# Router logits of a mixture-of-experts layer: high and low parts of the weights in one stationary operand, their logits added on VectorE

**Trace summary.** One profiled execution on the slowest core, in us unless ns is written; L12 is line 12 of the kernel. 1 busy time (PEld: TensorE's weight loads), 2 busy tenths in 40 slices (PEclk: granted clock), 3 DMA queues, 4 the chain that ended last, 5 costly groups with the idle time before them and its releaser, 6 DMA issues.

```text
span 1556.6 us, 26915 instructions
## 1 busy us (share of the span) xinstructions
PE 1464.2 (94%) x9518; PEld 1267.7 (81%) x9519; DVE 908.9 (58%) x1816; ACT 565.6 (36%) x929; POOL 507.9 (33%) x319
## 2 busy tenths in 40 slices
PE   4899999999999999999999999999999999999980
PEld 3787777888887877789989988898889999999980
DVE  6627853222225547955657777776777656666656
ACT  3426652211114012333343444344434333333434
POOL 2981150000000330224435545555555322222220
PEclk9999999999999999999999999999999999999995
DMA  8230011111115133698999999999999999999976
GB/s 297 96 108 28 15 35 41 55 41 54 47 48 216 29 142 144 235 295 257 270 281 299 320 327 310 305 313 327 316 303 316 358 365 380 373 375 376 372 243 229
DMA packets 113100, 347.95 MB, mean 224 GB/s; under 512 B 10001, under 2 KB 49455, under 8 KB 96647
## 3 DMA queue, kind: packets, MB, share of 16 engines
q1 hardware_dynamic: 87847, 261.50, 44.3%
q0 software_dynamic: 25184, 85.51, 22.1%
HBM read 286.94 MB, written 59.51 MB: 223 GB/s over the span
## 4 chain that ended last, share of the span: by engine, by line
PE 81%; DVE 8%; DMA 6%; ACT 2%; issue 2%; POOL 0%; SPq 0%; DVEq 0%; POOLq 0%; ACTq 0%
PE bank L1033 30%; PE bank L766 21%; PE bank L1074 10%; PE bank L922 5%; PE bank L1070 4%; DMA W<-in_w_exp_up_dram 4%; PE bank L1018 3%; PE bank L808 3%; DMA xg<-x_rows,gidx 1%; PE bank L1013 1%; ACT S_sb L1175 1%; DVE S_sb L1486 1%; DMA acc_rows<-ysb,sidx 1%; DVE small L1489 1%; PE bank L981 1%
## 5 line engine op out<-in xcount | busy, mean ns | idle before, releaser
L1033 PE MATMUL bank<-xgT,W 128*128 128x148 f32 (+2 forms) x4096 | 514.3, 286 | 3.8 <-DMA W<-in_w_exp_up_dram 2.4
L1033 PEld LDWEIGHTS bank<-xgT,W 128*128 128x128 f32 x4096 | 502.2, 191 | 4.4 <-issue 4.2
L705 POOL DMA_INDIRECT acc_rows<-ysb,sidx x100 | 203.6, 2036 | 456.5 <-DVE ysb L1820 203.9
L766 PE MATMUL bank<-XT,u_hi 128*128 128x512 f32 x768 | 238.5, 392 | 6.9 <-DVE XT L1427 4.2
L1855 DVE TENSOR_TENSOR wd_lo<-W,wd_hi 128x2048 fp32r<-128x2048 f32 x64 | 145.4, 2272 | 54.5 <-ACT wd_hi L1329 54.5
L766 PEld LDWEIGHTS bank<-XT,u_hi 128*128 128x128 f32 x768 | 144.3, 189 | 37.8 <-DVE XT L1427 4.9
L1422 DVE TENSOR_TENSOR u_lo<-u_raw,u_hi 128x1024 fp32r<-128x1024 f32 x38 | 56.4, 1490 | 166.1 <-ACT u_hi L1138 166.0
L677 POOL DMA_INDIRECT xg<-x_rows,gidx x77 | 120.0, 1559 | 101.6 <-DVE gidx L1712 73.0
L1329 ACT ACTIVATE wd_hi<-W 128x2048 fp32r<-128x2048 f32 x64 | 122.3, 1910 | 83.3 <-DMA W<-in_w_exp_down_dram 81.0
L766 PE MATMUL bank<-XT,u_lo 128*128 128x512 f32 x384 | 150.0, 391 | 0.0
L1332 ACT ACTIVATE sig<-bank 128x296 f32<-128x296 f32 (+2 forms) x64 | 26.1, 407 | 282.2 <-PE bank L1033 282.2
(11 more groups left out here) (307 smaller groups left out, 2337.5 us busy)
## 6 DMA issues: line engine op xcount, KB each, us to landing
W<-in_w_exp_gate_dram SPq DMA_DIRECT2D x64, 1024.0 KB, 7.8
W<-in_w_exp_up_dram SPq DMA_DIRECT2D x64, 1024.0 KB, 10.5
W<-in_w_exp_down_dram SPq DMA_DIRECT2D x64, 1024.0 KB, 13.7
u_raw<-in_w_in_dram SPq DMA_DIRECT2D x26, 512.0 KB, 4.1
xin<-in_x_dram SPq DMA_DIRECT2D x8, 512.0 KB, 3.7
x_part<-in_x_dram SPq DMA_DIRECT2D x8, 512.0 KB, 9.7
x_rows<-x_part POOLq DMA_DIRECT2D x8, 512.0 KB, 3.2
xh<-x_rows SPq DMA_DIRECT2D x8, 512.0 KB, 12.8
```

Of the source, the lines that this page charges most:

```text
L705: gp.indirect_dma_start(out=acc_dram[:, :], out_offset=bass.IndirectOffsetOnAxis(ap=sidx[j][0:size, c:c + 1], axis=0), in_=ysb[j % 2][0:si ...
L766: last = mm(out, (hi, lo)[a][:, cols_of(k)], rhs_of(k, b), start=i + q == 0, stop=i == len(chunks) - 1 and q == 2)
L1033: last = mm(bank[3 + q][:, f * SLOTS:f * SLOTS + slots], W[j][:, q * 2048 + c * FF + f * P:q * 2048 + c * FF + (f + 1) * P], xgT[j][:, c, ...
```

**Timings so far.**

| | before |
|---|---|
| median of 3 (lowest to highest) | 1557.65 us (1557.38 to 1561.02) |
| profiled execution, its own time | 1558.34 us |
| profiled execution, span | 1556.6 us |
| TensorE busy | 1464.2 us, 94% of the span |
| VectorE busy | 908.9 us, 58% |
| ScalarE busy | 565.6 us, 36% |
| chain that ended last, share on TensorE | 81% |
| TensorE, granted clock (mean) | 0.983 of full speed |

**Task.**

```python
def _moe(x, w_router, router_bias, ...):
    xt = x.reshape(T, D)                                  # 1024 x 1024
    scores = jax.nn.sigmoid(jnp.dot(xt, w_router).astype(jnp.float32))   # 1024 x 64
    biased = scores + router_bias.astype(jnp.float32)
    # top 4 of 8 groups, top 8 of the experts kept, gates, then per expert:
    #   gather its tokens, swiglu, scatter-add
    ...
    y = acc[:T] + _swiglu(xt, w_sg, w_su, w_sd)           # the shared expert
```

**Modification.**

`wr_hi` and `wr_lo` become the two halves of one tile, `wr_parts`, of 128 columns for each of the 8 chunks. One matmul with it gives the logits of the high weights in partitions 0 to 63 and those of the low weights in partitions 64 to 127. It is done for the high and for the low part of the tokens, so the product of the two low parts, which was not computed before, is now part of the sum. ScalarE copies the lower group from PSUM to SBUF, VectorE adds the upper group to it, and ScalarE's sigmoid reads the sum. Two semaphores are new.

```diff
-        wr_hi = at("wr_hi", 123 * KB, [P, ND, NE], f32r)
-        wr_lo = at("wr_lo", 125 * KB, [P, ND, NE], f32r)
+        wr_parts = at("wr_parts", 123 * KB, [P, ND, 2 * NE], f32r)
+        low_logits = at("low_logits", 84 * KB, [P, HALF])
...
                 for c in range(ND):
-                    for q, (a, b) in enumerate(SPLIT):
-                        last = mm(bank[4 + h][0:NE, :], (wr_hi, wr_lo)[a][:, c, :], XT[:, h, b, c, :],
-                                  start=c + q == 0, stop=c == ND - 1 and q == 2)
+                    for b in range(2):
+                        last = mm(bank[4 + h][:, :], wr_parts[:, c, :], XT[:, h, b, c, :],
+                                  start=c + b == 0, stop=c == ND - 1 and b == 1)
                 last.then_inc(logits_ready, 1)
...
-            A(wr_hi[:, :, :], wr[:, :, :], ACT.Copy).then_inc(wr_ready, 1)
+            A(wr_parts[:, :, 0:NE], wr[:, :, :], ACT.Copy).then_inc(wr_ready, 1)
...
             for h in range(2):
                 act.wait_ge(logits_ready, h + 1)
-                A(scoresT[0:NE, h * HALF:(h + 1) * HALF], bank[4 + h][0:NE, :], ACT.Sigmoid).then_inc(scoresT_ready, 1)
+                wait(act, scoresT_ready, h)
+                A(low_logits[0:NE, :], bank[4 + h][NE:2 * NE, :], ACT.Copy).then_inc(low_ready, 1)
+                act.wait_ge(logits_summed, h + 1)
+                A(scoresT[0:NE, h * HALF:(h + 1) * HALF], low_logits[0:NE, :], ACT.Sigmoid).then_inc(scoresT_ready, 1)
...
-            v.tensor_tensor(wr_lo[:, :, :], wr[:, :, :], wr_hi[:, :, :].bitcast(f32), ALU.subtract).then_inc(wr_ready, 1)
+            v.tensor_tensor(wr_parts[:, :, NE:2 * NE], wr[:, :, :], wr_parts[:, :, 0:NE].bitcast(f32), ALU.subtract).then_inc(wr_ready, 1)
...
             shared_h(1)
 
+            for h in range(2):
+                dve.wait_ge(low_ready, h + 1)
+                v.tensor_tensor(low_logits[0:NE, :], low_logits[0:NE, :], bank[4 + h][0:NE, :], ALU.add).then_inc(logits_summed, 1)
             dve.wait_ge(score_ready, 1)
```

More of the change, by code:

```diff
@@ L260, in build @@
         wr_ready = sem("wr_ready")
+        low_ready = sem("low_ready")
+        logits_summed = sem("logits_summed")
         sh_full = sem("sh_full")
```

**Outcome.** Change in run time: -0.21%.

| | before | after |
|---|---|---|
| median of 20 (lowest to highest) | 1558.62 us (1557.32 to 1561.99) | 1555.88 us (1552.47 to 1558.21) |
| ratio to before, 95% interval | | 0.9979 [0.9973, 0.9985] |
| profiled execution, its own time / span | 1558.34 / 1556.6 us | 1555.96 / 1554.2 us |

By the ratio the kernel became 3.3 us faster, with an interval of 2.3 to 4.2 us (1558.62 x 0.0021, 0.0015, 0.0027); the medians lie 2.7 us apart. The predicted gain was 2.3 us, 1555.4 us in all.

What follows compares the result with a forecast made beforehand. The prediction took the router's handover chain (logits, sigmoid, transposes, VectorE's selection, gathers) to set the end. Removing 3.7 us and adding 1.4 gave 2.3 us less: 1557.65 - 2.3 = 1555.4 us, range 1553.4 to 1558.0.

Steps and rivals of the forecast that it cites:

- 16 matmuls fewer are 3.68 us: Router logits on the chain: removing 16 of 48 matmuls, 0.230 us each, was to save 3.68 us.
- the wider weight loads cost nothing: Router matmuls: a full 128x128 stationary operand was to keep 0.230 us per matmul, so no added time.
- The copy on ScalarE and the addition on VectorE cost 1.4 us: Behind the second half's last router matmul: copy 0.60, addition 0.68, two handovers of about 0.05; 1.4 us added.
- What is won at the logits reaches the end, through VectorE's selection and the gathers: From router to expert loop: logits gain passes through selection, lists and gathers; nearly all 2.3 us expected at the end.
- The loads of expert weights move along, and the work behind keeps its order: Behind the router: weight loads wait for the shared expert's last product, so they move along; later work keeps relative order.
- The way to a slower kernel, gathers that land later: Gathers sharing DMA engines with weight loads: first landing as late as second loses 3.8 us against 2.3 won; 1559.2 us.
- a luckier landing of gathers: Gathers behind the selection: claimed the only way to double the gain to the 0.3% bound, 4.7 us; chance beyond it 0.06.

**Why the prediction was right, with one step that missed.**

The cause of the gain: the router's matmuls stand on the chain that ends in the first gather of tokens, and they became 3.75 us shorter (32 of them in 7.30 us, where 48 took 11.05), while the sum of the two groups of logits made the handover 1.38 us longer. The first gather came 2.4 us sooner after the router's start (42.12 us, before 44.56), and the kernel 3.3 us sooner at the end, with an interval of 2.3 to 4.2 us.

- **16 matmuls fewer are 3.68 us, and the wider weight loads cost nothing.** Right, 3.75 measured: 0.228 us for each of the 32 with 128 columns in the stationary operand, 0.230 for each of the 48 with 64. With the sum left out, so that only this saving stayed, the first gather came 3.7 us sooner and the kernel 4.4 us (2.7 to 6.2). The Trainium skill (TensorE: Matmul & The Clock Gate, Part 1, "Wait — 56ns, not 53.3ns?") puts the distance from the start of one matmul to the next at full clock at the 512 moving columns over the clock plus about 2.5 ns, 215.7 ns. That sum goes by the moving columns, and the trace agrees: the distance is nearly the same with 64 and with 128 stationary columns. Its size here is 228 ns, and the measurement decides.
- **The copy on ScalarE and the addition on VectorE cost 1.4 us.** Right: copy 0.60, addition 0.69 and sigmoid 0.64, 1.98 us with handovers where the sigmoid alone took 0.60. With the sum alone added to the kernel before, the gather came 1.3 us later; its time, 1.4 us more (from 0.3 less to 3.1 more), does not tell that from nothing.
- **What is won at the logits reaches the end, through VectorE's selection and the gathers.** Right. With the router's matmuls done twice, 7.25 us more of them put the gather 7.26 us later, and the kernel was 4.8 us slower than before (3.0 to 6.7), 7.3 less the 2.3 to 2.7 that the change wins.
- **The loads of expert weights move along, and the work behind keeps its order.** This step missed. The loads wait for TensorE's products of the shared expert, and they were issued only 0.8 us sooner after the router's start, not 2.3 (35.09 us, before 35.85). TensorE now waits 1.67 us for the second half of the scores where it had waited 0.29, and behind the wait it was granted the lower clock for a stretch (0.52 and 0.56 from 615.0 to 618.7 us), so that matmuls came 0.43 us apart. Four kernels have this empty wait: the changed one, the one before with the sum alone added, the one with the router's matmuls done twice, and the one with the 16 saved matmuls put back behind the transposes. They needed 1.6 us more from the start of the last transposes to the first weight load (25.50 us against 23.89 before; in the last of them 29.10, of which 3.65 are its 16 matmuls). With seven further matmuls in the wait there was no such stretch, and without the sum, where TensorE waits 0.29 us, there was none either. The Trainium skill (TensorE: Matmul & The Clock Gate, "HAM oscillation — how this bites in real kernels") names waits for DMA between bursts of matmuls, longer ones than this, as what brings the lower clock back. The traces agree in kind: filling the wait of 1.67 us took the lower clock away. They also show that a wait need not bring it: in the kernel with seven matmuls in this wait, a later one of 1.85 us, for the first gather, was followed by full clock.
- **Why that miss did not show.** The first gather waits for the later of two paths, VectorE's selection and TensorE's products of the shared expert, and the selection was the later one. Where TensorE released the gather, it came 6.51 us behind the first weight load. It came 8.71 us behind it in the kernel before and 7.03 in the changed one, so TensorE had 2.2 us of slack and has 0.5 us now. That this was enough is luck, since the forecast did not count it. With the 16 saved matmuls put back behind the transposes, off the router's chain, that slack was overrun: the gather came 3.1 us later than in the changed kernel, and the kernel took as long as the one before (1.0000, 0.9991 to 1.0009). With seven of the 16 in the empty wait, nine behind it and no lower clock, the gather was back at 42.18 us and the kernel 2.2 us faster than before (0.5 to 3.7). As much TensorE work as before and the gain still there: what counts is the chain to the first gather.
- **The way to a slower kernel, gathers that land later.** It did not come: the first took 8.66 us to land where it had taken 8.02, and the wait for the second, 11.85 us before, is no longer on the chain.

The measured gain is 1 us above the forecast, with the forecast at the edge of its interval. That extra is not explained. Up to the first gather the profiles have 2.4 us, and their ends lie 2.4 us apart as well. That the forecast time of 1555.4 us lies only 0.5 us under the measured 1555.88 is in part luck: it started from a median of three executions, 1557.65 us, and over 20 that kernel has 1558.62. The granted clock averaged over an execution goes with its time: the 11 executions of the changed kernel at 0.984 or 0.985 average 1554.4 us, the nine at 0.978 to 0.982 average 1557.4. A different share of clocks would be enough for 1 us, but no run isolates it. Behind the first gather the profiles do differ in it: the same 30 matmuls of the shared expert took 9.66 us before, 8.64 in the changed kernel, and 7.05 at full clock in the kernel with only seven matmuls added in the wait. That kernel was 4.7 us faster than before (3.0 to 6.4), though its gather came no sooner than in the changed one; so the first gather does not settle all of the end, and a luckier landing of gathers is not the only way to twice the forecast gain.

**What to carry to other kernels.**

A stationary operand of 64 columns took as long per matmul as one of 128 (0.230 and 0.228 us, with 512 moving columns). So two parts side by side save a third of a three-matmul split, and adding the halves costs one copy and one addition, which only the last group has to pay on the chain. Count what a longer handover does to the engine that waits behind it: an empty TensorE wait of 1.67 us cost it 1.6 us more in lower clock, and seven matmuls put into the wait took the stretch away. Where two paths meet, measure both from one common event, since the gain on one can be gone on the other without the total telling.

**What the runs showed of the hardware.**

- The TensorE wait of 1.67 us for the scores was followed by a stretch at 1.2 GHz in the profile of each of the four kernels that had it. In the four without it (0.29 us in its place, or seven matmuls in the wait) none came there. It cost TensorE 1.6 us.
- A wait does not always bring it: behind one of 1.85 us for the first gather the clock stayed at 2.4 GHz in one kernel (30 matmuls in 7.05 us), and behind one of the same length at the same place it fell in another (9.01 us).
- At 1.2 GHz matmuls with 512 moving columns came 0.43 us apart, at 2.4 GHz 0.228.
- Executions of the changed kernel differ by up to 6 us (1552.47 to 1558.21), and the faster ones mostly have the higher mean granted clock: 1557.4 us on average at 0.978 to 0.982, 1554.4 us at 0.984 and 0.985.
